# Reordered attention chain and weight splits five units ahead in an eight-core f32 transformer trunk

**Trace summary.** How to read it: one execution, slowest core, us unless ns; L and a number is a source line. 1 busy time by engine, 2 the same in 40 slices (tenths; PEclk the granted TensorE clock), 3 DMA queues, 4 the chain that set the end, 5 groups by cost and what they waited for, 6 DMA issues and landing times.

```text
span 456.6 us, 5386 instructions; the slowest of 8 cores (452.9 to 456.6 us)
## 1 busy us (share of the span) xinstructions
PE 439.7 (96%) x2080; PEld 353.3 (77%) x2080; DVE 341.4 (75%) x357; ACT 279.8 (61%) x330; POOL 27.4 (6%) x50
## 2 busy tenths in 40 slices
PE   7999999999999999999999999989898999999994
PEld 5788787777887787888888888877666788888883
DVE  3883698999517979666776755288898999999882
ACT  4771983745326877466644743367577987777751
POOL 3000001000001510000000000121000100000000
PEclk9799999999999999999999999989999999999999
DMA  7999935976539667756657566371699999999941
GB/s 204 333 274 349 327 116 151 304 283 230 184 99 286 238 207 249 255 195 238 214 197 260 194 227 228 117 252 24 217 302 337 359 298 339 350 339 337 346 184 46
DMA packets 17243, 110.62 MB, mean 242 GB/s; under 512 B 2675, under 2 KB 2675, under 8 KB 4670
## 3 DMA queue, kind: packets, MB, share of 16 engines
q1 hardware_dynamic: 17122, 109.98, 71.7%
q10 hardware_dynamic: 96, 0.30, 0.3%
HBM read 109.49 MB, written 0.52 MB: 241 GB/s over the span
## 4 chain that ended last, share of the span: by engine, by line
PE 81%; DVE 8%; ACT 5%; issue 2%; DMA 1%; POOL 1%; DVEq 0%; POOLq 0%; SPq 0%; ACTq 0%
PE ps L560 51%; PE ps L567 22%; DVE WL L1226 3%; ACT WH L957 2%; PE ps L693 1%; DMA h_own<-x_own 1%; DVE XS L1263 1%; PE ps L707 1%; PE ps L669 1%; PE ps L706 1%; PE ps L695 1%; PE ps L735 1%; ACT prob L1176 1%; ACT XS L1010 1%; DVE prob L1559 0%
## 5 line engine op out<-in xcount | busy, mean ns | idle before, releaser
L1226 DVE TENSOR_TENSOR WL<-raw,WH 128x2048 fp32r<-128x2048 f32 x96 | 217.9, 2285 | 44.0 <-ACT WH L957 43.7
L957 ACT ACTIVATE WH<-raw 128x2048 fp32r<-128x2048 f32 x98 | 185.8, 1915 | 26.4 <-PE ps L560 14.9
L560 PE MATMUL ps<-WH,XS 128*128 128x512 f32 (+1 forms) x496 | 124.5, 392 | 0.5 <-DVE XS L1263 0.3
L560 PEld LDWEIGHTS ps<-WH,XS 128*128 128x128 f32 x496 | 92.0, 189 | 20.3 <-DVE XS L1263 1.2
L560 PE MATMUL ps<-WL,XS 128*128 128x512 f32 (+1 forms) x248 | 65.8, 386 | 0.0
L560 PE MATMUL ps<-WH,HS 128*128 128x512 f32 x240 | 59.6, 390 | 0.0
L560 PEld LDWEIGHTS ps<-WL,XS 128*128 128x128 f32 x248 | 46.1, 188 | 9.5
L560 PEld LDWEIGHTS ps<-WH,HS 128*128 128x128 f32 x240 | 44.9, 188 | 9.4
L567 PE MATMUL ps<-WH,XS 128*128 128x512 f32 (+1 forms) x160 | 45.0, 405 | 1.8 <-DVE XS L1259 1.1
L567 PE MATMUL ps<-WL,XS 128*128 128x512 f32 (+1 forms) x160 | 43.0, 392 | 0.2
L567 PEld LDWEIGHTS ps<-WH,XS 128*128 128x128 f32 x160 | 29.6, 197 | 8.7 <-DVE XS L1259 1.5
(11 more groups left out here) (176 smaller groups left out, 398.3 us busy)
## 6 DMA issues: line engine op xcount, KB each, us to landing
raw<-weights SPq DMA_DIRECT2D x98, 1024.0 KB, 11.0
ln<-ln_gb SPq DMA_DIRECT2D x4, 512.0 KB, 15.0
g_post<-gains SPq DMA_DIRECT2D x4, 512.0 KB, 8.4
raw<-weights SPq DMA_DIRECT2D x2, 512.0 KB, 8.2
h_own<-x_own SPq DMA_DIRECT2D x1, 512.0 KB, 5.9
y<-xn_own SPq DMA_DIRECT2D x2, 256.0 KB, 2.1
h_halo<-x_halo SPq DMA_DIRECT2D x1, 256.0 KB, 6.9
ws_oo<-ws_first SPq DMA_DIRECT2D x1, 256.0 KB, 19.0
```

The costliest lines, as they stand in the source:

```text
L560: mm = nc.tensor.matmul(dst, own_part(x, k, part), half_weights(w, u)[:, slot * width:(slot + 1) * width], start=k == first, stop=k == last)
L957: nc.scalar.activation(WH[i % WB][:, :], raw[r][:, :], ACT.Copy).then_inc(w_hi, 1)
L1226: nc.vector.tensor_tensor(WL[RAW[i][0]][:, :], raw[RAW[i][0]][:, :], f(WH[i % WB][:, :]), ALU.subtract).then_inc(w_lo, 1)
```

**Old kernel.**

| what | value |
|---|---|
| time, median of 2 runs | 457.02 us (456.79 to 457.24) |
| the profiled execution's own time | 458.44 us |
| its span on the slowest core (core 5) | 456.6 us; the cores 452.9 to 456.6 us |
| PE / DVE / ACT / POOL busy | 439.7 / 341.4 / 279.8 / 27.4 us |
| PE busy, 0 to 40 us | 36.22 of 40 us |
| PE busy, 40 to 290 us | 248.56 of 250 us |
| PE busy, 290 to 350 us (the norm, the keys, the attention) | 54.29 of 60 us |
| PE busy, 350 to 457 us | 100.59 of 107 us |
| chain that ended last | PE 81%, DVE 8%, ACT 5%, issue 2%, DMA 1% |

**Computes.**

```
def swa_sink_mixer(hn, k_band, v_band, w_q, sinks, w_o, cos, sin):
    q = apply_rope((hn @ w_q).reshape(bsz, seq, N_Q_HEADS, HEAD_DIM), cos, sin)
    ...
    s = jnp.einsum('bnckgd,bnmkd->bnkgcm', q, k_band) * scale
    s = jnp.where(valid, s, MASK_VALUE)
    mx = jnp.maximum(jnp.max(s, axis=-1, keepdims=True), sink)
    p = jnp.exp(s - mx)
    p = p / (jnp.sum(p, axis=-1, keepdims=True) + jnp.exp(sink - mx))
    o = jnp.einsum('bnkgcm,bnmkd->bnckgd', p, v_band)
    return o.reshape(bsz, seq, N_Q_HEADS * HEAD_DIM) @ w_o

def reference(x, ...):
    for layer in range(2):
        if layer == 1: k_band, v_band = shared_kv(h, ...)
        hn = rms_norm(h, norm_mix_pre[layer])
        mix = gmlp_mixer(hn, ...) if layer == 0 else swa_sink_mixer(hn, k_band, v_band, ...)
        h = h + rms_norm(mix, norm_mix_post[layer])
        ff = swiglu(rms_norm(h, norm_ffn_pre[layer]), ...)
        h = h + rms_norm(ff, norm_ffn_post[layer])
    return h
```

**Change tried.** Three things. (1) `NW` goes from 4 to 5, so that every `hi` and `lo` is issued one unit further ahead; in the attention and around it the calls are renumbered by one to match, and in VectorE's stream the two `lo` that stood right behind `maxima(0)` and `queries(1)` thin out. WB stays 5. (2) TensorE does the second query projection's WL passes together, then the second queries' transposes, masks and scores, and only then `probs_back(0)` and `values(0)`. (3) ScalarE copies the second queries behind the first exponentials, ahead of `copy_probs(0)`; VectorE turns the second queries behind `maxima(0)`, ahead of `normalise(0)`.

```
-NW = 4
+NW = 5
@@ TensorE, behind scores(0)
             for e in range(2):
-                if e:
-                    keep_warm(TR, WARM_SCORES)
                 pe.wait_ge(w_lo, U_Q + e + 3)
                 own_pass(XQ, 0, WL, U_Q + e + 2, second_q[e], BANK, last=KT - 1).then_inc(unit_done, 1)
-            probs_back(0)
+            keep_warm(TR, WARM_SCORES)
+            queries(1)
             mask_rows(1, 0)
-            values(0)
-            queries(1)
             mask_rows(1, 1)
             pe.wait_ge(q_copied, 2)
             scores(1)
+            probs_back(0)
+            values(0)
             out_units(0, lambda: probs_back(1))
@@ ScalarE, behind norm(2)
-            hi(U_Q + 2)
+            hi(U_Q + 3)
             ...
             hi(U_KV + NW)
             hi(U_Q + NW)
             act.wait_ge(k_tr, 1)
             nc.scalar.activation(kT[...], ps[:, TR + 1, 0:2 * P], ACT.Copy).then_inc(k_copied, 1)
             ...
             exps(0, 0)
             exps(0, 1)
+            queries(1)
             copy_probs(0)
             out_hi(0)
-            queries(1)
-            hi(U_O + 1)
-            hi(U_O + 2)
             exps(1, 0)
             exps(1, 1)
+            hi(U_O + 2)
+            hi(U_O + 3)
             copy_probs(1)
-            hi(U_O + 3)
+            hi(U_G1)
             out_hi(1)
-            hi(U_G1)
             hi(U_G1 + 1)
+            hi(U_G1 + 2)
             square_own(3, 0)
             square_own(3, 1)
-            hi(U_G1 + 2)
+            hi(U_G1 + 3)
             ...
-            hi(U_G1 + 3)
+            hi(U_G1 + 4)
@@ VectorE
-                split_bias(i)
+                if i < N_V:
+                    split_bias(i)
             ...
-                    half_lo(U_Q, 0)
+                    half_lo(U_Q + 1, 0)
             ...
-            for i in range(1, NW):
+            for i in range(2, NW):
                 lo(U_G0 + i)
             ...
-            half_lo(U_Q, 1)
+            half_lo(U_Q + 1, 1)
             xt_lo(2, "q", 1)
-            lo(U_Q + 1)
+            lo(U_Q + 2)
             ...
             queries(0)
-            lo(U_Q + 2)
+            lo(U_Q + 3)
             dve.wait_ge(sink_turned, 1)
             maxima(0)
-            lo(U_Q + 3)
+            queries(1)
             normalise(0)
-            queries(1)
+            maxima(1)
             lo(U_O)
             out_lo(0)
-            maxima(1)
             lo(U_O + 1)
             normalise(1)
             lo(U_O + 2)
+            lo(U_O + 3)
             out_lo(1)
-            lo(U_O + 3)
             lo(U_G1)
+            lo(U_G1 + 1)
             ...
-            half_lo(U_G1 + 1, 0)
+            half_lo(U_G1 + 2, 0)
             xt_lo(3, "o", 0)
-            half_lo(U_G1 + 1, 1)
+            half_lo(U_G1 + 2, 1)
             xt_lo(3, "o", 1)
             dve.wait_ge(h_root, TILE[3, "o"] + 1)
-            for i in range(2, NW):
+            for i in range(3, NW):
                 lo(U_G1 + i)
```

**Outcome.** Run time went up by 1.4%.

| | before | changed |
|---|---|---|
| time, median | 458.81 us (10 runs) | 464.65 us (11 runs) |
| ratio of the undisturbed runs | | 1.0139, 95% interval 1.0116 to 1.0162 |
| the profiled execution | 458.44 us, core 5 the slowest, span 456.6 us | 463.6 us, core 7 the slowest, span 461.8 us |
| spans of the cores | 452.9 to 456.6 us | 456.7 to 461.8 us |

The kernel is slower by 1.4%, about 6.4 us (0.0139 x 458.8). Four of the ten and three of the eleven runs fell in a slower state with a lower granted clock; they are in the medians, but not in the ratio. The forecast was 463.5 us from 457.0, 6.5 us slower.

The account below looks back on a forecast made before the run. TensorE was taken to wait for a chain across three engines, with TensorE-bound work behind it. 457.0 plus 5.0 (delay), 0.6 (order) and about 0.9 (clock) gave 463.5 us, 8 in 10 between 460.0 and 466.5.

Parts of the forecast that it names:

- The main cause: On ScalarE, unit U_O+1's rounding moves ahead of the keys' copy and waits for a load landing at about 327.6 us.
- 5.0 us of delay of the first scores: In the attention, the first scores move from 325.64 to about 330.6 us, while TensorE idles.
- the landing time of the quickest load of that stretch: Load of U_O+1, issued at 320.79 us, would take 6.8 us like the quickest one and land at about 327.6.
- The step on the clock: If TensorE's clock falls in the pause, the passes behind cost 1 to 2 us more; about 0.9 us in the sum.
- The step on the order itself: In the attention's chain, the new order puts the second output projection at about 348.5 instead of 347.85 us, 0.6 later.
- ScalarE sets the second projection: Roundings ahead of the second probabilities' and output copies make ScalarE set the second output projection, at about 348.5 us.
- the first values: In the attention's chain, the first values come later by about 3 us in the new order.
- The second scores: In the attention's chain, the second scores would end about 3.5 us earlier in the new order.
- The sum: Whole kernel: 457.0 + 5.0 + 0.6 + about 0.9 = 463.5 us.
- the start and the stages bound by TensorE: Outside the attention's chain, the start, with one more unit rounded ahead, and the bound stages should not change.

**Why the prediction came out right, and which of its terms did not.**

- **The main cause was the one foretold: a single rounding, moved on ScalarE ahead of the keys' copy, waits for a load that cannot start in time.** Splitting weights five units ahead instead of four puts the rounding of unit U_O+1 ahead of the keys' copy. That unit is the first in a slot that opens only when VectorE is done with the memory under it. ScalarE waited 8.01 us, as the load went out at 319.97 us and landed at 326.53. The Trainium skill, page "Perfetto Trace Analysis", section "Tensor Engine Instruction (MATMUL, LD_WEIGHTS)", says of ScalarE, VectorE and GpSimd that they are strict FIFO; the trace agrees, since the keys' copy, whose input was there at about 323.1 us, began at 328.35. With the load alone let out early, and every instruction in the same order, the attention's stretch (from the keys' transposes to those of the next norm) fell from 38.94 to 31.60 us on core 7, the slowest. With the one move alone in the old kernel the stretch rose from 32.58 to 37.52 us. The size was right too for the slowest core: 5.0 us of delay of the first scores were forecast, 4.90 measured there, and 3.1 to 4.7 us on the other seven.
- **The delay was forecast from the landing time of the quickest load of that stretch, 6.8 us on core 5, and that row was near enough.** The load in question landed after 4.83 to 6.56 us, depending on the core, and the 6.56 us fell on the core that was slowest in this execution. On core 5 itself it landed after 5.67 us, and the first scores were 3.99 us late, not 5.0.
- **The step on the clock had the right mechanism and the wrong size: 0.9 us was put in the sum (1 to 2 us in the text), and it was 2.4 us.** TensorE's granted clock fell from 1.00 to 0.50 in the pause. With small transposes filling the pause the clock stayed full and the stretch from the first scores on fell from 32.10 to 29.68 us. The new order is what makes the fall dear: behind the scores stand eight WL passes (3.69 us at the lower clock, 2.13 at the full one), and the second queries' rotation, transposes and scores wait for them. In the old order, with a pause of nearly the same length (4.97 against 5.23 us), first to second scores grew only by 0.91 us, since there the WL passes have slack.
- **The step on the order itself was wrong in sign: 0.6 us later was forecast, and the new order makes the stretch 1.0 us shorter.** With the load early or the rounding moved back, the second scores began 6.74 us behind the first, not 10.87; the first output projection 11.39 us behind them, not 11.91; the second output projection 9.84 us behind that, not 10.31. Counted from the first scores of the trace before (325.64 us), the second projection would begin at 346.9 us, where 348.5 was forecast. What the forecast had right is that ScalarE sets the second projection, with its roundings ahead of the copies. The term that was mis-sized lies ahead of that: the first values (the multiplication of the first half's probabilities by the values) were forecast about 3 us later, and came 1.09 us later, 9.61 us behind the first scores and not 8.52. The second scores came 4.13 us earlier, where 3.5 was forecast, and between their end and the first values it took 1.77 us, where the two forecasts left about 3.0 us: the copy of the probabilities starts 0.70 us after the start of eight transposes that last 1.09 us, and not behind them. The 1.9 us by which the values were put too late are enough for the 1.6 us of the projection. Core 7, the kernel before and then the changed kernel with the load early:

```profile
332.48 1.08 PE L897 MATMUL ps<-pT,val 128*64 128x256 f32 x8 [0.26 <-ACT pT L1183]
```
```profile
339.18 1.10 PE L879 MATMUL ps<-kT,qT 64*64 64x128 f32 x32 [0.35 <-ACT qT L1169]
...
345.92 1.10 PE L879 MATMUL ps<-kT,qT 64*64 64x128 f32 x32 [0.26 <-ACT qT L1169]
...
346.95 1.09 PE L887 MATMUL ps<-ident,prob 128*128 128x128 f32 x8
...
347.65 1.09 ACT L1182 ACTIVATE pT<-ps 128x512 f32<-128x512 f32 x2 [1.78 <-PE ps L887]
...
348.79 1.08 PE L897 MATMUL ps<-pT,val 128*64 128x256 f32 x8 [0.74 <-ACT pT L1182]
...
360.41 2.12 PE L560 MATMUL ps<-WH,OS 128*128 128x512 f32 x8 [0.51 <-ACT OS L1187]
```

- **The sum was nevertheless 6.5 us for 6.36, and that is luck, because two misses cancelled:** the clock 1.5 us too small, the order 1.6 us too large. The measured terms of core 7 are 4.90 us of delay, 2.4 us of clock and 1.0 us gained by the order, 6.3 us together.
- **That the start and the stages bound by TensorE would not change, held.** The keys' transposes began at 319.2 to 322.5 us, against 320.1 to 323.7 before, and from the end of the attention's stretch to the end of the core's span it was 100.3 to 100.7 us, against 100.2 to 100.7 before. With the late load removed the whole kernel, five units ahead everywhere, took 0.9986 of the time before (0.9962 to 1.0011) on a chip at a granted clock of 0.88. The 1.0 us gain of the order is inside that interval, and not shown by it; it is shown by the stretch alone.
- **What stays open:** with the one move alone (the rounding ahead of the keys' copy, all else as before) the whole kernel took 1.0052 of the time before (1.0032 to 1.0071) on a chip at a granted clock of 0.88. That is about 2.6 us (0.0052 x 494), less than the 2.9 to 4.9 us that the cores' stretches lost against those at full clock. There core 7, with the longest stretch, is not among the cores that end last, which explains a part; not all of it was settled.

**What to carry to other kernels.**

Before a prefetch distance is raised by one, walk each engine's own stream and ask of every call that moves which load it waits for, when that load may be issued at the earliest, and what stands behind it in the stream. A distance that costs nothing in a steady stage can put one wait for memory that is not free yet ahead of the only copy that everyone needs. And price a pause of TensorE with the work behind it: it costs its length, and then the lower clock on whatever of that work lies on the chain.

**What the runs showed of the hardware.**

- In the changed kernel the same 1 MB load, issued 316.7 to 320.0 us after each core's own start, was usable 4.83 us after its issue on core 0 and 4.93 on core 6, but 6.34 us on core 1 and 6.56 us on core 7. A per-core spread of 1.7 us in one load became a spread of 2 us in the kernel's stretch, which before was 0.09 us.
- In the kernel before with the one rounding moved, pauses of 3.13 us (core 6) and 3.20 us (core 4) in front of the same instructions let the clock fall at a different point: 1.10 and 1.99 us for the same 32 matmuls. Of two almost equal pauses one cost the chain 0.9 us and the other nothing.
- The kernel before took 457 to 459 us in its undisturbed runs and 494 us on another chip, where the granted clock from 40 to 280 us was 0.87 (core 0 of the changed kernel with the load let out early) instead of 1.00.
  The Trainium skill, page "TensorE: Matmul & The Clock Gate", section "Seeing it yourself", describes a limiter that takes a die to 13/16 of the clock once three of its cores run dense matmuls. In the first trace all eight cores were over 98% busy in that stretch at a granted clock of 1.00, so it did not act there; on the other chip the mean of 0.87 lay between 13/16 (0.81) and full.
